# Squared-norm spread behind K's last step, three probability places, reordered lists, GpSimd's late splits released

**Profiler page.** The page is one execution under the profiler, slowest core; times in us unless marked ns, Lnnn a source line. Parts: engine busy times, 40 slices in busy tenths (PEclk is TensorE's granted clock), DMA queues, the critical chain, the costliest instruction groups (busy, mean ns, idle before and its releaser), DMA issues.

```text
span 216.5 us, 2783 instructions; the slowest of 8 cores (212.7 to 216.5 us)
## 1 busy us (share of the span) xinstructions
PE 189.7 (88%) x948; PEld 156.8 (72%) x948; DVE 130.1 (60%) x319; ACT 124.8 (58%) x210; POOL 118.5 (55%) x66
## 2 busy tenths in 40 slices
PE   7889999479999999998069999998999999589970
PEld 7667888168888888885058888998788886468850
DVE  0437601679559759887997582580437572893534
ACT  3557768794444554463765363433369893874640
POOL 1034000030793999566099992029544898999550
PEclk9999999999999999999859988998889999979996
DMA  4999999938236859460640048763656567833002
GB/s 104 283 304 341 333 337 308 316 100 250 39 111 210 238 178 232 69 207 11 122 159 0 3 159 285 234 193 102 204 183 201 191 200 228 243 106 100 0 0 97
DMA packets 13726, 37.77 MB, mean 174 GB/s; under 512 B 2176, under 2 KB 4608, under 8 KB 13712
## 3 DMA queue, kind: packets, MB, share of 16 engines
q1 hardware_dynamic: 13568, 37.34, 56.4%
q10 hardware_dynamic: 144, 0.26, 0.3%
HBM read 34.38 MB, written 0.52 MB: 161 GB/s over the span
## 4 chain that ended last, share of the span: by engine, by line
PE 49%; DVE 12%; DMA 10%; ACT 9%; SPq 8%; issue 5%; POOL 3%; POOLq 1%; DVEq 1%; ACTq 0%
PE banks L539 11%; PE banks L541 11%; PE banks L540 11%; DMA wraw<-units 10%; PE banks L612 7%; ACT junk_high L889 4%; SPq L388 4%; POOL wlo L470 3%; PE banks L753 3%; PE banks L742 2%; SPq L370 2%; PE banks L766 2%; DVE ge L1124 2%; DVE cand L1126 2%; ACT whi L798 1%
## 5 line engine op out<-in xcount | busy, mean ns | idle before, releaser
L470 POOL TENSOR_TENSOR wlo<-wraw,whi 128x1024 fp32r<-128x1024 f32 x26 | 61.7, 2397 | 62.2 <-ACT whi L798 38.2
L798 ACT ACTIVATE whi<-wraw 128x1024 fp32r<-128x1024 f32 x24 | 24.8, 1051 | 12.7 <-DMA wraw<-units 12.6
L539 PE MATMUL banks<-whi,xh 128*128 128x512 f32 x72 | 29.6, 411 | 0.0
L541 PE MATMUL banks<-whi,xl 128*128 128x512 f32 x72 | 29.3, 406 | 0.0
L540 PE MATMUL banks<-wlo,xh 128*128 128x512 f32 x72 | 29.3, 406 | 0.0
L539 PE MATMUL banks<-xh,whi 128*128 128x512 f32 x64 | 25.2, 394 | 2.3 <-DVE Kf L1008 1.3
L540 PE MATMUL banks<-xl,whi 128*128 128x512 f32 x64 | 24.9, 390 | 0.0
L541 PE MATMUL banks<-xh,wlo 128*128 128x512 f32 x64 | 24.9, 389 | 0.0
L889 ACT ACTIVATE junk_low<-key,cand 128x512 bf16<-128x512 f32 x16 | 11.5, 721 | 11.2 <-DVE cand L1126 8.0
L889 ACT ACTIVATE junk_high<-key,cand 128x512 bf16<-128x512 int16 x16 | 11.5, 721 | 10.4 <-DVE cand L1126 10.4
L539 PEld LDWEIGHTS banks<-whi,xh 128*128 128x128 f32 x72 | 14.4, 201 | 2.9
(11 more groups left out here) (202 smaller groups left out, 440.2 us busy)
## 6 DMA issues: line engine op xcount, KB each, us to landing
wraw<-units SPq DMA_DIRECT2D x30, 512.0 KB, 4.4
rows<-x_rows SPq DMA_DIRECT2D x8, 512.0 KB, 17.8
xraw<-xT SPq DMA_DIRECT2D x7, 512.0 KB, 11.1
more_raw<-units SPq DMA_DIRECT2D x5, 512.0 KB, 4.5
whi_raw<-units SPq DMA_DIRECT2D x4, 512.0 KB, 5.1
iqraw<-w_iq SPq DMA_DIRECT2D x2, 520.0 KB, 20.3
adm<-admit SPq DMA_DIRECT2D x2, 512.0 KB, 4.7
xg<-own_T SPq DMA_DIRECT2D x1, 520.0 KB, 5.5
```

The costliest lines, as they stand in the source:

```text
L470: g.tensor_tensor(unit_lo(n), unit_raw(n), unit_hi(n).bitcast(F32), ALU.subtract).then_inc(S["w_lo"], 1)
L539: mm(acc, lh, rh, start=first, stop=False)
L541: return mm(acc, ll, rh, start=False, stop=last)
L798: A(unit_hi(n), unit_raw(n), ACT.Copy).then_inc(S["v_w_hi"] if n in V_UNITS else S["w_hi"], 1)
```

**Starting point.**

| | before |
|---|---|
| median of 3 runs | 216.24 us |
| profiled execution, its own time | 218.32 us |
| its span (slowest core, number 6) | 216.5 us |
| spans of the 8 cores | 212.7 to 216.5 us |
| busy, share of the span: TensorE / VectorE / ScalarE / GpSimd | 88 / 60 / 58 / 55 % |

**Task.**

```
xn = rms_norm(x, g_pre);  proj = xn @ w_in
h, b, c, z_conv, q, k, v, z_attn, q_idx, k_idx, w_idx = split(proj)
y_conv = b * causal_conv3(c * h) * silu(z_conv)
score  = sum_h w_idx[h] * relu(q_idx[h] . k_idx)         # only keys of admissible chunks
keep the 256 best keys of each query; softmax(q.k/8) over these; o = p @ v
y = concat(y_conv, o * silu(z_attn)) @ w_out;  out = x + rms_norm(y, g_post)
```

**Change tried.** The diagonal on VectorE and its two products are replaced by eight transposes of the norms' columns, and ScalarE copies rbc before it rounds unit 2. VectorE scales K's first blocks between the indexer key's sums, and builds the squared-norm diagonals later. The squared norm's spread (with r2_diag) moves from ahead of V tile 4 to right behind K's last step, its copy B from step 23 to 10 of the search; the queries' transposes now wait for that copy and tile 7 for the queries' low parts; Q moves from step 20 to 17. The second head of the first pair uses banks 2 and 3 instead of 5 and 6, so S0 waits for hT and S1 for u. Pr has three places. GpSimd's wait for the bias is dropped, and its convolution goes after unit 24. The convolution's gated product is made in two halves of channels. The three lists are reordered.

```diff
@@ -94,27 +94,27 @@
-W5.0 W5.1 S3 W5.2 W5.3 T4 O3 Y T5 O4 F0 F1 T6 O5 F2 F3 T7 O6 F4 F5 O7 F6 F7""")
-ACT_STEPS = steps("""h21 h22 h23 h24 e0 e1 h25 t0 e2 ta h26 t1 g0 g1 o0 e3 h27 h28 t2 o1 h29 e4 g2 tc h30 t3 e5 g3 o2 h31 h32 g4 t4 h33
-e6 o3 g5 h34 t5 h35 o4 e7 h36 g6 t6 h37 o5 g7 t7 h38 o6 h39 o7""")
-DVE_STEPS = steps("""u m0 m1 m2 p0 r0 ga r1 m3 p1 o0 r2 m4 p2 r3 o1 gz m5 p3 o2 r4 gb m6 p4 r5 o3 yq m7 p5 o4 r6 p6 o5 r7 p7 o6 o7""")
+W5.0 W5.1 S3 W5.2 T4 W5.3 O3 T5 Y O4 F0 F1 T6 O5 F2 F3 T7 O6 F4 O7 F5 F6 F7""")
+ACT_STEPS = steps("""h21 h22 h23 h24 e0 e1 h25 t0 e2 e3 ta t1 g0 g1 o0 h26 h27 h28 t2 e4 o1 g2 h29 e5 tc t3 g3 o2 h30 h31 e6 g4 h32 g5 h33
+t4 e7 o3 h34 t5 h35 o4 g6 h36 t6 h37 o5 g7 h38 t7 h39 o6 o7""")
+DVE_STEPS = steps("""u m0 m1 m2 p0 m3 r0 r1 ga p1 o0 r2 m4 p2 m5 r3 o1 gz p3 r4 o2 r5 m6 m7 p4 gb o3 r6 yq p5 o4 p6 r7 o5 p7 o6 o7""")
-CONV_AFTER = 31
-TASKS = {3: ["P"], 7: ["R4", "R5"], 8: ["R6", "R7"], 17: ["V0"], 18: ["V1"], 19: ["V2"], 20: ["Q"], 22: ["V3"],
-         23: ["B"], 25: ["V4"], 27: ["V5"], 28: ["H20"], 32: ["V6", "V7"]}
+CONV_AFTER = 24
+TASKS = {3: ["P"], 7: ["R4", "R5"], 8: ["R6", "R7"], 10: ["B"], 17: ["Q", "V0"], 18: ["V1"], 19: ["V2"], 21: ["V3"],
+         24: ["V4"], 27: ["V5"], 28: ["H20"], 32: ["V6", "V7"]}
@@ -150,7 +150,6 @@
-        diag, _, _ = place("diag", [P, TILES, P], F32, o_KL)
@@ -229,7 +228,7 @@
-        Pr, o_Pr, e = place("Pr", [P, 2, SEQ], F32, X)
+        Pr, o_Pr, e = place("Pr", [P, 3, SEQ], F32, X)
@@ -259,7 +258,7 @@
-            diag_ready rbc_psum rbc_ready ki_psum ki_tmp ki_sum ki_rope ki_hi ki_lo iq_psum iq_ready iq_rope qiT_psum qi_hi qi_lo
+            rbc_psum rbc_ready ki_psum ki_tmp ki_sum ki_rope ki_hi ki_lo iq_psum iq_ready iq_rope qiT_psum qi_hi qi_lo
@@ -278,6 +277,10 @@
+        def s_bank(a):
+            return 2 if a == 1 else 5 * (a % 2)
@@ -525,8 +528,6 @@
-                if n == POOL_UNITS[1]:
-                    pool.wait_ge(S["bias_ready"], 1)
@@ -576,9 +577,11 @@
-            pe.wait_ge(S["diag_ready"], 1)
+            pe.wait_ge(S["rstd_ready"], 1)
-                mm(pb[b], ones[:], diag[:, 4 * n:4 * n + 4, :].rearrange("p t s -> p (t s)"), start=True, stop=True).then_inc(S["rbc_psum"], 1)
+                for t in range(4):
+                    i = nc.tensor.transpose(pb[b][:, t * P:(t + 1) * P], rstd[:, 4 * n + t:4 * n + t + 1].to_broadcast((P, P)), ident[:])
+                i.then_inc(S["rbc_psum"], 1)
@@ -664,6 +667,10 @@
+            pe.wait_ge(S["q_ready"], 1)
+            pe.wait_ge(S["r2_built"], 2)
+            mm(pb[7][:, 0:OWN], ones[:], r2_diag[:], start=True, stop=True).then_inc(S["r2_psum"], 1)
@@ -673,7 +680,7 @@
-                        pe.wait_ge(S["r2_ready"], 1)
+                        pe.wait_ge(S["qT_lo"], 1)
@@ -692,13 +699,10 @@
+                    pe.wait_ge(S["r2_ready"], 1)
-                if t == 4:
-                    pe.wait_ge(S["qT_lo"], 1)
-                    pe.wait_ge(S["r2_built"], 2)
-                    mm(pb[7][:, 0:OWN], ones[:], r2_diag[:], start=True, stop=True).then_inc(S["r2_psum"], 1)
@@ -730,27 +734,29 @@
-                        pe.wait_ge(S["u_ready"], 1)
+                        pe.wait_ge(S["h_ready"], 1)
+                    if a == 1:
+                        pe.wait_ge(S["u_ready"], 1)
-                                i = mm(pb[5 * half + n], q[r:r + HD, a, :], k[r:r + HD, a, cols], start=first, stop=last)
+                                i = mm(pb[s_bank(2 * a + half) + n], q[r:r + HD, a, :], k[r:r + HD, a, cols], start=first, stop=last)
-                        pe.wait_ge(S["h_ready"], 1)
+                        pe.wait_ge(S["s_masked"], 2)
-                            i = nc.tensor.transpose(pb[2 + hf][:, jj * P:(jj + 1) * P], Pr[:, a % 2, j * P:(j + 1) * P], ident[:])
+                            i = nc.tensor.transpose(pb[2 + hf][:, jj * P:(jj + 1) * P], Pr[:, a % 3, j * P:(j + 1) * P], ident[:])
@@ -779,7 +785,7 @@
-                    pe.wait_ge(S["yc_lo"] if a < 4 else S["ya_lo"], 1 if a < 4 else a - 3)
+                    pe.wait_ge(S["yc_lo"] if a < 4 else S["ya_lo"], a // 2 + 1 if a < 4 else a - 3)
@@ -838,10 +844,10 @@
-            round_unit(2)
+            round_unit(2)
@@ -924,7 +930,7 @@
-                    A(Pr[:, a % 2, :], Pr[:, a % 2, :], ACT.Exp, bias=nmax[:, a:a + 1], scale=-1.0, accum_out=rsum[:, a:a + 1]).then_inc(S["p_ready"], 1)
+                    A(Pr[:, a % 3, :], Pr[:, a % 3, :], ACT.Exp, bias=nmax[:, a:a + 1], scale=-1.0, accum_out=rsum[:, a:a + 1]).then_inc(S["p_ready"], 1)
@@ -982,23 +988,9 @@
-            dve.wait_ge(S["rstd_ready"], 1)
-            dve.wait_ge(S["ident_ready"], 2)
-            V.tensor_tensor(diag[:], ident[:].unsqueeze(1).to_broadcast((P, TILES, P)),
-                            rstd[:].unsqueeze(2).to_broadcast((P, TILES, P)), ALU.mult).then_inc(S["diag_ready"], 1)
-            halo = rstd[:, TILES - 2:TILES - 1]
-            V.tensor_scalar(half_rstd[:], own, 0.5, None, ALU.mult)
-            V.scalar_tensor_tensor(half_rstd2[:], own, 0.5, own, ALU.mult, ALU.mult)
-            V.tensor_scalar(r2_diag[:, HALO:OWN], ident[:], own, own, ALU.mult, ALU.mult).then_inc(S["r2_built"], 1)
-            V.tensor_scalar(r2_diag[:, 0:HALO], ident[:, P - HALO:P], halo, halo, ALU.mult, ALU.mult).then_inc(S["r2_built"], 1)
-            for n in range(2):
-                dve.wait_ge(S["ki_tmp"], n + 1)
-                cols = slice(n * HALF, (n + 1) * HALF)
-                V.tensor_tensor(kk[0:HD, cols], pb[n][0:HD, :], ks[0:HD, cols], ALU.add).then_inc(S["ki_sum"], 1)
@@ -1017,11 +1009,24 @@
+            scale_k(0)
+            scale_k(1)
+            for n in range(2):
+                dve.wait_ge(S["ki_tmp"], n + 1)
+                cols = slice(n * HALF, (n + 1) * HALF)
+                V.tensor_tensor(kk[0:HD, cols], pb[n][0:HD, :], ks[0:HD, cols], ALU.add).then_inc(S["ki_sum"], 1)
+            scale_k(2)
+            scale_k(3)
-            for j in range(4):
-                scale_k(j)
+            halo = rstd[:, TILES - 2:TILES - 1]
+            dve.wait_ge(S["rstd_ready"], 1)
+            dve.wait_ge(S["ident_ready"], 2)
+            V.tensor_scalar(half_rstd[:], own, 0.5, None, ALU.mult)
+            V.scalar_tensor_tensor(half_rstd2[:], own, 0.5, own, ALU.mult, ALU.mult)
+            V.tensor_scalar(r2_diag[:, HALO:OWN], ident[:], own, own, ALU.mult, ALU.mult).then_inc(S["r2_built"], 1)
+            V.tensor_scalar(r2_diag[:, 0:HALO], ident[:, P - HALO:P], halo, halo, ALU.mult, ALU.mult).then_inc(S["r2_built"], 1)
@@ -1164,13 +1169,13 @@
-                    b0 = 5 * (a % 2)
+                    b0 = s_bank(a)
-                    if a >= 2:
-                        dve.wait_ge(S["t_psum"], 2 * (a - 1))
-                    V.tensor_tensor_reduce(Pr[:, a % 2, :], banks[:, b0:b0 + 2, :].rearrange("p b s -> p (b s)"), bias[:],
+                    if a >= 3:
+                        dve.wait_ge(S["t_psum"], 2 * (a - 2))
+                    V.tensor_tensor_reduce(Pr[:, a % 3, :], banks[:, b0:b0 + 2, :].rearrange("p b s -> p (b s)"), bias[:],
@@ -1200,12 +1205,27 @@
-                    flat_cv = cv[:].rearrange("p b s -> p (b s)")
-                    V.tensor_tensor(yTh[:, 0:CB, :].rearrange("p b s -> p (b s)"), pb[7], flat_cv, ALU.mult).then_inc(S["yc_hi"], 1)
-                    V.tensor_tensor(pb[7], pb[7], flat_cv, ALU.mult).then_inc(S["y_conv"], 1)
-                    dve.wait_ge(S["yc_hi"], 1)
-                    dve.wait_ge(S["y_conv"], 1)
-                    V.tensor_tensor(yTl[:, 0:CB, :].rearrange("p b s -> p (b s)"), pb[7], yTh[:, 0:CB, :].bitcast(F32).rearrange("p b s -> p (b s)"), ALU.subtract).then_inc(S["yc_lo"], 1)
+                    part = [slice(2 * h, 2 * h + 2) for h in range(2)]
+                    gate = [pb[7][:, 2 * h * P:(2 * h + 2) * P].rearrange("p (b s) -> p b s", s=P) for h in range(2)]
+                    def y_high(h):
+                        V.tensor_tensor(yTh[:, part[h], :], gate[h], cv[:, part[h], :], ALU.mult).then_inc(S["yc_hi"], 1)
+                    def y_whole(h):
+                        V.tensor_tensor(gate[h], gate[h], cv[:, part[h], :], ALU.mult).then_inc(S["y_conv"], 1)
+                    def y_low(h):
+                        dve.wait_ge(S["yc_hi"], h + 1)
+                        dve.wait_ge(S["y_conv"], h + 1)
+                        V.tensor_tensor(yTl[:, part[h], :], gate[h], yTh[:, part[h], :].bitcast(F32), ALU.subtract).then_inc(S["yc_lo"], 1)
+                    y_high(0)
+                    y_whole(0)
+                    y_high(1)
+                    y_low(0)
+                    y_whole(1)
+                    y_low(1)
```

**Estimate beforehand.** TensorE's 8.4 us stall at the squared norm's spread was taken as the largest wait. Two meetings: -10.1 + 2.3 = -7.8, 208.4; three: -7.8 + 2.3 + 1.4 = -4.1, 212.1; forecast the middle, 210.3 us, range 204.6 to 214.2.

**After the run.** The kernel now needs 1.5% less time.

The changed kernel takes 212.92 us (median of 4 executions, 211.96 to 213.26), the kernel before, timed beside it, 216.21 us (215.16 to 216.42): a ratio of 0.985, 95% interval 0.9805 to 0.9895, or 3.3 us. The forecast was 210.3 us, and its sum for three meetings on the mask 212.1.

A forecast was written before the change was run, and what follows sets the result against it.

The forecast's parts named there:

- three meetings: GpSimd's splits of units 21 to 23 each prolong one of scan, comparison and bias write: S0 7.8 us earlier, 212.1 us.
- the 145 that was to mean "wrong": Sign at S0's start: before 140 or after 145 us would show the forecast wrong.
- two meetings: Splits of units 21 and 22 prolong scan and comparison, bias write precedes unit 23: S0 10.1 us earlier, 208.4 us.
- the first and the third rival: The rivals (1), at 206.2 us, and (3), at 213.6 us.
- the lists: Late stage: the new orders put work ahead of copies TensorE waits for, 2.3 us more waiting, bounds 0 and 4.
- the clock behind the pause: With three meetings TensorE pauses 4.6 us before S0; charged with 1.4 us of lost clock.
- the four other places: Late stage, O2, O4, F0 and O7: TensorE waits 0.7 us at each, 2.8 together.
- (1): Mask: no meeting with splits matters, or units 21 to 23 land late; S0 at 139.5, 206.2 us; chance 0.22.
- (2): Mask: GpSimd keeps its turn while it has work; S0 at 146.5, 214.6 us; chance 0.10.
- (3): S0 to F7: TensorE's clock stays at 0.83 of full, 3.3 us more, 213.6 us; chance 0.12.
- (4): End: F7 waits for unit 39's late load, up to 7.5 us, 217.8 us, slower than before; chance 0.06.
- The move to tile 3 or 7: V tiles: the change only moves the stall there; needs a delay over 7 us; counted with (4), chance 0.06.

The follow-up runs named there:

- hold put back: The changed kernel with GpSimd's wait for the bias put back ahead of unit 21: 208.88 us, ratio to before 0.9627.
- the release alone: The kernel before with only GpSimd's wait for the bias removed: 217.07 us, ratio 1.0016.
- the run with the old ones: The changed kernel with the three hand-written lists of the kernel before, GpSimd's wait for the bias still removed: 211.13 us, ratio 0.9729.
- The front alone: The kernel before with only norms spread by transposes, rbc copied before unit 2 is rounded and VectorE's order around them: 213.67 us, ratio 0.9839.

**Why the prediction was right, point by point.**

**Right.** No wait at the spread; iq transposes 1.8 us earlier in the mean (1.85 forecast; 2.7 on core 6, whose rows the forecast was read from); the clock at 110 us restored. The meetings went as the earlier trace rows let one expect: from the start of V6's rest to the ends of scan, comparison, bias write and hT the sum for three meetings had 6.2, 9.7, 13.1 and 13.8 us, and core 1 shows 6.4, 9.7, 13.0 and 13.6. S0 was to come 7.8 earlier and came 7.7 earlier in the mean. Two of the prediction's signs were missed by a little: the comparison took 2.94 us, not over 3, and on core 1 S0 starts at 145.31, past the 145 that was to mean "wrong" (143.1 to 144.4 on the other cores). The Trainium skill, "SBUF — State Buffer", section "Who interferes with whom", says that the second to issue blocks fully; the trace agrees on both sides: the scan began inside split 21, which took 2.72 us from 133.20, and ended 2.15 us after it, nearly its 2.29 alone, and the four splits together took 13.63 us where the held ones took 9.44 (core 0, hold put back).

**The choice that was left to the middle.** Whether unit 23 gets between comparison and bias write was called open, with two meetings at 208.4 and three at 212.1, and the forecast went to 210.3. It was three on every core: 0.04 us after the comparison's end the bias write began (141.33), and it took 3.26. The engines take turns here, one split to one operation, so a row of ready splits meets each operation in turn.

**The number.** 212.1 was 0.8 short, and the measured 212.92 lies above the forecast's own range (208.4 to 212.1). The stated range (204.6 to 214.2) also holds the times of the first and the third rival, 206.2 and 213.6, so the time alone decides nothing between them; the stretched operations and the clock in the trace do. (The chances given for a faster kernel add up to some 0.93, not 0.90.) That 212.1 came so near is in part luck, as two errors of opposite sign met. In the two profiled executions the gain is 5.1 us, 1.0 more than the sum's 4.1. But the sum took differences read in an execution of 218.32 us off a median of 216.24. Part of that execution's extra time was clock: from H's start to S0's it took 16.4 us in the mean, at 0.85 to 0.94 of the clock, while the release alone, the same kernel but for the splits, took 15.3 at 1.00. The profiled execution of before lies 2.1 over its median and that of the changed kernel 0.3 over its own, so by the medians the gain is 1.8 less, 3.3.

**Terms that were mis-sized, on the way to that sum.** (a) C was to start with hardly any wait, since H would end at 131.4; on core 1 H ended at 130.1 and C waited 3.0 (2.5 in the mean). The search came as forecast, at 127.1 in the mean (127.05; 128.5 on core 1, where the second load of the index weights came late, 126.3 on core 6), and V's rest hangs on it. V ended earlier than the 124.2 forecast: at 122.8 on core 1, 121.0 on core 6 and 121.9 in the mean. The forecast had left the clock of the last V tiles as it was, and that was low on core 6 of before:

```profile
122.00:135.50 13.50, 13.50 (x54) 11.22 (x53) 6.90 (x26) 6.94 (x15) 9.20 (x4) 0.82 0.55 183
```

At 0.82 these 13.5 us hold some 2.4 (13.5 x 0.18, an estimate) that the sum did not count; in the changed kernel V ran at 1.00 to its end. Behind the pause C's first 16 matmuls ran mostly at the lower level, 1.5 us more. In the whole change the stretched mask hides this; with the hold put back C alone sets S0 on seven cores (140.7 on core 3), and S0 comes 11.5 us earlier in the mean, not the 12.3 of the rival without a meeting. That is 0.8 of the 2.7 us between its 206.2 and the 208.9 measured then; most of the rest is the base of the sum, as above, since that run's profiled execution, 208.01, is 10.3 under that of before (10.0 forecast). (b) The late stage: from S0 on 2.6 us were lost in the mean, against 2.3 for the lists and 1.4 for the clock behind the pause, 3.7 in all. The lists alone are worth 1.8 by the median of the run with the old ones, 2.8 by its trace (56.7 against 59.5); T5 waits 2.5 (2.3 forecast), W4.0 1.5 (1.2), the four other places 1.9 in all on core 1 instead of 2.8. With the hold put back, and so without the pause before S0 on seven cores, the stretch still takes 59.0: the pause cost some 0.5 there, not 1.4. (c) The front alone was worth about 3 in the median instead of its 1.85, for a reason that stays open; and the convolution after unit 24 cost nothing in this schedule, as forecast: TensorE waits for no split at W4.1 on any core. With five splits held ahead of it, it cost 4.5 to 5.

**The rivals.** (1) fell with 4.33, 2.94 and 3.26. (2) fell: VectorE gets its turn after each split. (3) fell: from 152 to 164 the clock was 1.00 on all cores, and 0.94 on core 1 from S0 to the last matmul, with 0.64 from 145.3 to 150 and 0.74 from 184 to 190, behind the waits at S0 and T5, and 1.00 between and after these. The 0.83 that this rival started from was on cores 6 and 7 of before alone; the other six had 0.99 to 1.00. (4): nothing waits for unit 39. The move to tile 3 or 7 did not show either.

**What to carry to other kernels.**

When a stall goes, ask what it had been hiding: work that cost nothing beside it (here three splits beside the mask) may land on the new critical path, and a guard that looked idle is then worth more than before. Where two engines block one another in turns, as here, count the ready instructions on the one side: each of them can stretch one on the other. Take differences off the time of the execution in which they were read, or read them in one that is near the median. And holding a row of work back is only cheap if nothing long, such as a convolution, stands in the same queue ahead of what the next stage needs.

**What was not expected of the hardware.**

The lower clock came back behind pauses of TensorE of some 3 us, shorter than the 8.4 of before: 0.69 from 131 to 135 us and 0.64 from 145.3 to 150 us on core 1, after waits of 2.96 and 3.42. The cores of one execution differ in it: from 131 to 135 us core 6 was granted 0.57 and cores 0 and 5 had 1.00, though C had waited 2.6 to 2.9 on all three; core 2, where it waited 0.8, had 1.00 too. On the other hand 39 us of unbroken work, from 51 to 90 us, ran at 1.00 on all cores of before; what decided about the 0.83 of the earlier trace rows and the 0.85 to 0.94 in the H and C blocks of before was not found. In slices of 1 us that 0.83 is 0.81 from 152 to 162 and 1.00 from 163; cores 4 and 5 had 0.81 from 138 to 147 while cores 6 and 7 had 1.00. In the trace of the release alone the H and C blocks ran at 1.00 on all cores.
